# Convolution taps moved from VectorE to ScalarE (products) and GpSimd (sums)

### What is the reference?

```python
CONV_CH, CONV_KERNEL = 512, 31
def conformer_conv(val, gate, conv_w, conv_b, ln_g, ln_b, w_out):
    u = val * jax.nn.sigmoid(gate)
    y = lax.conv_general_dilated(u, conv_w[:, None, :], window_strides=(1,),
        padding=[(CONV_KERNEL - 1, 0)], feature_group_count=CONV_CH, ...) + conv_b
    mean = jnp.mean(y, axis=-1, keepdims=True)
    var = jnp.mean(jnp.square(y - mean), axis=-1, keepdims=True)
    return jax.nn.silu((y - mean) * lax.rsqrt(var + LN_EPS) * ln_g + ln_b) @ w_out
```

### Which lines change?

The four operations of a tap become ScalarE activations with a scale per partition. Tap 0 (with the bias) is written into `cy`, taps 1 to 30 into one of two buffers, `tap_out`. GpSimd adds each buffer, as one operation of 128x1024, to `cy`; ScalarE refills a buffer once GpSimd has added it. ScalarE does six taps before the level loop, two ahead of each of levels 2 to 5, two in each chunk, and the last seven after the first seven gates. The taps' calls on VectorE go; its 10 weight splits that stood between them come as 2 before and 8 after the normalisation of the recurrent output, and it waits for `cy_ready` before `yb_in`.

```diff
+        tap_out = [sq[:].rearrange("p k n -> p (k n)")[:, RT * SEQ * j:RT * SEQ * (j + 1)].rearrange(
+            "p (m n) -> p m n", n=SEQ) for j in range(2)]
...
         @block.gpsimd
...
+            for t in range(1, CK):
+                pool.wait_ge(tap_ready, RT * (t + 1))
+                if t > 1:
+                    pool.wait_ge(tap_added, t - 1)
+                g.tensor_tensor(cy, cy, tap_out[t % 2], ALU.add).then_inc(tap_added, 1)
+            pool.wait_ge(tap_added, CK - 1)
+            pool.sem_inc(cy_ready, 1)
...
         @block.scalar
...
+            tap = [0]
+            def taps(count):
+                for t in range(tap[0], tap[0] + count):
+                    if t > 2:
+                        act.wait_ge(tap_added, t - 2)
+                    for m in range(RT):
+                        u_ = U[:, m, META + t:META + t + SEQ]
+                        w_ = par[:, 128 + RT * t + m:129 + RT * t + m]
+                        if t == 0:
+                            ins = a.activation(cy[:, m, :], u_, ACT.Identity, scale=w_, bias=par[:, 256 + m:257 + m])
+                        else:
+                            ins = a.activation(tap_out[t % 2][:, m, :], u_, ACT.Copy, scale=w_)
+                        ins.then_inc(tap_ready, 1)
+                tap[0] += count
+            taps(6)
             for lv in range(1, LEVELS):
+                if lv > 1:
+                    taps(2)
                 for tt in range(3):
...
                 a.activation(Uc[p0:p0 + CH].rearrange("p h v -> p (h v)"), pb[p0:p0 + CH, :], ACT.Copy).then_inc(free(f"U_{c}"), 1)
+                taps(2)
...
                     a.activation(GAB[:, m, :], pb[:, 0:SEQ], ACT.Sigmoid).then_inc(free(f"gl{m}"), 1)
+                    if tap[0] < CK:
+                        taps(1)
...
         @block.vector
...
-            tap = [0]
-            def taps(count):
-                for t in range(tap[0], min(tap[0] + count, CK)):
-                    settle()
-                    for m in range(RT):
...
-                        if t == 0:
-                            mark(v.tensor_scalar(cy[:, m, :], u_, w_, pr(0, m), ALU.mult, ALU.add))
-                        else:
-                            mark(v.scalar_tensor_tensor(cy[:, m, :], u_, w_, cy[:, m, :], ALU.mult, ALU.add))
-                    if t == CK - 1:
-                        settle()
-                        dve.sem_inc(cy_ready, 1)
-                tap[0] += count
...
                     v.tensor_tensor(xx, xx, pb[0:n, :], ALU.subtract).then_inc(free(f"YX{lv}_{tt}"), 1)
-                    taps(1)
...
                 dve.sem_inc(st_ready, 1)
-                taps(1)
...
-            for j in range(11):
-                taps(1)
-                if j > 0:
-                    split_low()
+            split_low(2)
             dve.wait_ge(rs_ready, RS_AT["gn"])
...
             link(v.tensor_tensor(owk, owk, gg, ALU.mult))
+            split_low(8)
+            dve.wait_ge(cy_ready, 1)
             dve.sem_inc(yb_in, 1)
```

More of the change, by code:

```diff
@@ L451, in build @@
             "mt_ready", "yc_ready", "st_ready", "owk_ready", "osq_ready"))
+        tap_ready, tap_added = map(sem, ("tap_ready", "tap_added"))
         cy_ready, csq_ready, cin_ready, cin_sig, yb_in, mix_ready = map(sem, (
@@ L1294, in _ @@
             dve.sem_inc(zf_ready, 1)
-            tap = [0]
-            def taps(count):
-                for t in range(tap[0], min(tap[0] + count, CK)):
-                    settle()
-                    for m in range(RT):
-                        u_ = U[:, m, META + t:META + t + SEQ]
-                        w_ = par[:, 128 + RT * t + m:129 + RT * t + m]
-                        if t == 0:
-                            mark(v.tensor_scalar(cy[:, m, :], u_, w_, pr(0, m), ALU.mult, ALU.add))
-                        else:
-                            mark(v.scalar_tensor_tensor(cy[:, m, :], u_, w_, cy[:, m, :], ALU.mult, ALU.add))
-                    if t == CK - 1:
-                        settle()
-                        dve.sem_inc(cy_ready, 1)
-                tap[0] += count
             wait_out(dve, *[f"nat{s_}_{tt}" for tt in range(3) for s_ in range(3)])
```

### What does the profiler show before the change?

One profiled execution on the slowest core, in us unless ns is written; L12 is line 12 of the kernel. 1 busy time (PEld: TensorE's weight loads), 2 busy tenths in 40 slices (PEclk: granted clock), 3 DMA queues, 4 the chain that ended last, 5 costly groups with the idle time before them and its releaser, 6 DMA issues.

```text
span 1822.2 us, 25533 instructions
## 1 busy us (share of the span) xinstructions
PE 1401.3 (77%) x9511; PEld 1096.3 (60%) x9511; DVE 1255.6 (69%) x2214; ACT 584.9 (32%) x994; POOL 628.4 (34%) x634
## 2 busy tenths in 40 slices
PE   5989999986699997867889876266666666666665
PEld 4978999975699996767879876122222222222221
DVE  4556774476777446768767649997777878686655
ACT  3355663346366334531135333111111111111111
POOL 8000000010000000000000157777777777777775
PEclk9989999988799998988769888688888888888889
DMA  5521555534265552310024436999999999999997
GB/s 181 182 93 54 181 187 179 183 106 139 70 184 185 166 181 89 120 47 3 3 82 150 139 116 247 403 394 369 362 395 362 394 394 395 375 380 380 370 396 316
DMA packets 205973, 407.94 MB, mean 224 GB/s; under 512 B 10610, under 2 KB 136860, under 8 KB 205868
## 3 DMA queue, kind: packets, MB, share of 16 engines
q0 software_dynamic: 74096, 269.52, 38.5%
q1 hardware_dynamic: 131152, 136.39, 23.3%
q10 hardware_dynamic: 620, 0.68, 0.1%
HBM read 405.49 MB, written 1.05 MB: 223 GB/s over the span
## 4 chain that ended last, share of the span: by engine, by line
PE 49%; issue 16%; DVE 14%; DMA 9%; POOL 9%; ACT 3%; POOLq 0%; DVEq 0%; SPq 0%; ACTq 0%
PE bank L1682 12%; PE bank L1684 12%; PE bank L1683 12%; PE bank L2017 5%; POOL wring L668 4%; DMA sq<-in_expert_v_dram,eidx 4%; DMA wring<-in_expert_v_dram,eidx 3%; POOL arena L668 3%; PE bank L1876 2%; PE bank L1667 1%; POOL sq L668 1%; DVE w_a_low L1056 1%; DMA wring<-in_sb_w_qkv_dram 1%; DVE w_d_low L1056 1%; DMA arena<-in_expert_u_dram,eidx 1%
## 5 line engine op out<-in xcount | busy, mean ns | idle before, releaser
L1056 DVE TENSOR_TENSOR w_a_low<-wring,w_a_high 128x1024 fp32r<-128x1024 f32 x184 | 225.1, 1229 | 160.7 <-ACT w_a_high L728 159.3
L2017 PE MATMUL bank<-wring,arena 128*128 128x512 f32 x340 | 201.6, 734 | 151.4 <-DMA wring<-in_expert_v_dram,eidx 98.0
L658 POOL TENSOR_TENSOR w_d_low<-wring,w_d_high 128x1024 fp32r<-128x1024 f32 x16 | 38.9, 2434 | 670.2 <-ACT w_d_high L728 670.2
L728 ACT ACTIVATE w_a_high<-wring 128x1024 fp32r<-128x1024 f32 x184 | 193.2, 1055 | 206.0 <-PE bank L1684 203.2
L2017 PEld LDWEIGHTS bank<-wring,arena 128*128 128x128 f32 x340 | 72.8, 231 | 277.6 <-issue 186.6
L1682 PE MATMUL bank<-h_high,w_a_high 128*128 128x256 f32 x768 | 218.8, 285 | 13.8 <-DVE h_low L1064 13.3
L1553 DVE CUSTOM_DVE_ANT_0 arena<-wring,arena 128x1024 f32<-128x1024 f32 x135 | 165.5, 1226 | 79.5 <-DMA wring<-in_expert_u_dram,eidx 74.9
L1683 PE MATMUL bank<-h_low,w_a_high 128*128 128x256 f32 x768 | 218.4, 284 | 0.0
L1684 PE MATMUL bank<-h_high,w_a_low 128*128 128x256 f32 x768 | 218.0, 284 | 0.0
L995 ACT ACTIVATE arena<-ident,arena 128x128 f32<-128x128 f32 x182 | 67.3, 397 | 410.3 <-PE bank L2017 369.0
L1682 PEld LDWEIGHTS bank<-h_high,w_a_high 128*128 128x128 f32 x768 | 147.0, 191 | 15.6 <-issue 14.1
(11 more groups left out here) (363 smaller groups left out, 3552.2 us busy)
## 6 DMA issues: line engine op xcount, KB each, us to landing
wring<-in_mlp_w_dram SPq DMA_DIRECT2D x64, 1024.0 KB, 5.4
wring<-in_w_in_dram SPq DMA_DIRECT2D x19, 1024.0 KB, 5.1
wring<-in_sb_w_qkv_dram SPq DMA_DIRECT2D x12, 1024.0 KB, 6.6
wring<-in_rg_w_in_dram SPq DMA_DIRECT2D x8, 1024.0 KB, 5.8
wring<-in_w_q_dram SPq DMA_DIRECT2D x8, 1024.0 KB, 5.7
wring<-in_sb_w_o_dram SPq DMA_DIRECT2D x4, 1024.0 KB, 5.0
wring<-in_rg_w_o_dram SPq DMA_DIRECT2D x4, 1024.0 KB, 5.5
wring<-in_w_o_dram SPq DMA_DIRECT2D x4, 1024.0 KB, 5.4
```

The lines of the kernel that those rows point to most:

```text
L658: g.tensor_tensor(unit(n, 1), raw_unit(n), unit(n, 0).bitcast(F32), ALU.subtract).then_inc(w_split, 1)
L728: a.activation(unit(n, 0), raw_unit(n), ACT.Copy).then_inc(w_high, 1)
L1056: v.tensor_tensor(unit(n, 1), raw_unit(n), unit(n, 0).bitcast(F32), ALU.subtract).then_inc(w_split, 1)
L2017: last = mm(y_banks[tt][half][:, :], diag[:, n % DIAGS, :], grow(j)[:, 512 * half:512 * (half + 1)], start=False, stop=True, skip_group_ch ...
```

### What were the times without the change?

| | |
|---|---|
| median of 3 runs | 1826.23 us (1826.14 to 1832.36) |
| the profiled execution's own time | 1823.96 us |
| its span in the trace | 1822.2 us |
| TensorE matmul (PE) busy | 1401.3 us, 77% |
| VectorE (DVE) busy | 1255.6 us, 69% |
| ScalarE (ACT) busy | 584.9 us, 32% |
| GpSimd (POOL) busy | 628.4 us, 34% |
| level loop with taps | about 845 to 889 us |
| five chunks | about 889 to 927 us |
| gate projections | about 940 to 988 us |

### Faster or slower?

Slower: a run takes 0.55% more time than it did.

The changed kernel took 1837.17 us (median of 32 runs, 1829.03 to 1848.28) against 1826.18 us (median of 32 runs of the kernel before beside it). The ratio is 1.0055, 95% interval 1.0039 to 1.0071: slower by 7 to 13 us. The execution that was profiled took 1829.89 us, less than the median; the stage in which the time is lost lies well ahead of the end and is read from the trace there. The two profiled executions ended 5.9 us apart (1823.96 and 1829.89 us), the medians 11.0 us; what comes behind the mark was not taken apart. In what follows the traces are compared up to a mark: the start of GpSimd's first weight subtraction (`w_q`, just behind the changed stretch), 1041.31 us in the trace before and 1053.01 us in the trace after.

A forecast was written before the change was run, and what follows sets the result against it. Bound: TensorE's 8.8 us per level once VectorE drops its taps, and TensorE in the gates; 5.7 + 0.5 + 1, some 7 to 8 us saved, passed on to the end, gives 1818.5 us, 8 in 10 between 1811 and 1827.

The forecast's parts named there:

- VectorE sets the pace in the levels; without its taps TensorE's stops vanish, 5.7 us.: In the levels, 856 to 880 us: three TensorE stops of 1.63 us and two of 0.42 us vanish, 5.7 us.
- About 1.5 us from the chunks.: Five chunks behind the levels: about 0.5 us, plus about 1 us of the last chunk's tap of 1.67 us.
- What is added: a GpSimd add of 2.4 us per tap, done in time.: Levels onward: 128x1024 adds, 4.9 of 8.8 us per level, all 30 (73 us) done before sums are wanted near 970 us.
- TensorE is the limit in the gate stage, so the 11 taps that sat there give nothing.: Behind the chunks: TensorE busy 20.00 of 20 us from 950 to 970 us, so removing 11 taps saves nothing.
- The strongest way to slower: adds hold VectorE up ... 1840 us.: Adds take twice 2.4 us or hold VectorE; ScalarE waits for buffers; near 1840 us; slower by over 0.5%: 0.11.

### Why was the prediction wrong?

Forecast: 1818.5 us, range 1811 to 1827, with 0.11 for slower by over 0.5%. Measured: 1837.17 us, 0.55% slower. The main cause: GpSimd's adds hold up VectorE's operations on SBUF operands, those with two SBUF inputs above all. One that starts while an add runs ends only after it, whatever its own length: 0.68 us became up to 2.86 us. With the adds alone left out the kernel took 1815.6 us, 0.62% faster than before (0.38 to 0.86%); with them it is 0.55% slower. The difference to the kernel before, in traces from VectorE's first matrix operation ahead of the levels to GpSimd's first weight subtraction behind the changed stretch: +6.7 us ahead of the levels, −8.3 us in the levels, −1.6 us in the chunks, +13.7 us in the gates, −0.2 us after them, in sum +10.3 us.

- **"VectorE sets the pace in the levels; without its taps TensorE's stops vanish, 5.7 us."** Right in mechanism, mis-sized. TensorE ran 1151 matmuls without a stop, and the levels took 40.2 us in place of 48.5 us: 8.3 us. The stops that were summed lay between 856 and 880 us. What was left out lies in part behind them: from the last stop to the first copy behind the levels the kernel before took 6.4 us at a granted clock of 0.74, TensorE busy all the time, and the changed kernel 4.9 us at full clock. That is another 1.5 us; the last 1.1 us are spread over the levels and were not traced. The two windows, before and after (columns as in the stage table of the kernel before):

```profile
879.90:886.40 6.50, 6.46 (x137) 6.49 (x139) 6.25 (x15) 0.63 (x2) 0.00 (x0) 0.74 0.02 5
881.20:886.10 4.90, 4.90 (x144) 4.90 (x140) 2.05 (x3) 1.20 (x2) 0.00 (x0) 1.00 0.02 3
```

- **"About 1.5 us from the chunks."** 1.6 us was measured, but by luck: without the adds it is 4.3 us, and the adds take 2.7 us of it back, 2.2 us of that at the four weight splits behind the chunks (6.79 us in place of 4.63 us). Inside the chunks two operations were held as well (2.50 us in place of 0.43 us), but VectorE's next wait for TensorE was shorter by as much (2.05 us in place of 4.13 us), and the five chunks up to those splits lost only 0.3 us.
- **"What is added: a GpSimd add of 2.4 us per tap, done in time."** Here the sum failed. The add's own time was right (2.48 us mean, 74.3 us in all, the last one done before the sums were wanted), and it was booked as if it cost nothing to anybody else. VectorE's first matrix operations went from 0.68 us to as much as 2.86 us, and the levels started 6.7 us late; that alone gave most of the levels' gain back. In the gates the same hold cost 13.7 us.
- **"TensorE is the limit in the gate stage, so the 11 taps that sat there give nothing."** True of the kernel before, and of the changed one without adds (36.8 us both). What the prediction didn't ask is what the new order exposes: 8 weight splits now stand behind the normalisation of the recurrent output. It takes about 5 us when free and 15.8 us with adds beside it, so TensorE waited 10.9 us for a split and then ran at a granted clock of 0.53 for 6 us. With the splits put ahead of the normalisation, and all adds kept, the kernel took 1824.26 us (ratio 0.9986, 0.9966 to 1.0006). With only the last seven adds left out, and the order as changed, it took 1824.09 us (ratio 0.9985, 0.9962 to 1.0008). Either half of the cause, taken away, gives back the whole 13.7 us.
- **"The strongest way to slower: adds hold VectorE up ... 1840 us."** The way and the size were right (1837 us); its weight was not. ScalarE's wait for a free buffer, which the sentence joined to it, played no part: in the changed kernel ScalarE stood 3.0 us in it, all ahead of the levels, and then was idle for 10.87 us more before TensorE had a product for it to copy.

The profile before already showed the hold. VectorE and GpSimd near 1086 and 1094 us, before (timeline; `L658` is GpSimd's weight subtraction):

```profile
1085.59 2.42 POOL L658 TENSOR_TENSOR w_d_low<-wring,w_d_high 128x1024 fp32r<-128x1024 f32 x1 [1.34 <-ACT w_d_high L728]
...
1085.76 0.87 DVE L1488 MAX8 arena<-arena 128x8 f32<-128x128 f32 x4
...
1094.15 2.39 POOL L658 TENSOR_TENSOR w_d_low<-wring,w_d_high 128x1024 fp32r<-128x1024 f32 x1 [0.45 <-ACT w_d_high L728]
...
1094.20 2.38 DVE L1524 CAST arena<-bt 128x32 f32<-128x32 uint32 x1
1096.49 0.17 DVE L1525 CAST arena<-bt 128x32 f32<-128x32 uint32 x1
```

Two casts of the same shape stand one behind the other: the one that starts beside a GpSimd subtraction takes 2.38 us and ends with it, the other takes 0.17 us. Not every operation that reads SBUF alone is held: four `MAX8`, with one input each, ran in 0.87 us within another subtraction. Whoever asked the trace how VectorE's rows behave where GpSimd computes would have had the price of a hold. The Trainium skill states the rule on its page "SBUF — State Buffer", in "Who interferes with whom": a VectorE instruction with two inputs in SBUF contends with a GpSimd instruction that reads SBUF, the later one waits for the whole of the other, and one with at most one SBUF input (outside the two-port modes) doesn't contend. The traces agree: 2.86 us against 0.67 us for two SBUF inputs, 0.76 us for a pair of operations on PSUM beside the same adds, holds that shrink with the length of the add, and four `MAX8` with one SBUF input that were not held. The casts have one SBUF input too, and were held; whether they ran in a two-port mode no run shows.

### What carries over to other kernels?

In these traces work moved to GpSimd cost up to the time of its instruction at each VectorE operation with two SBUF inputs that met it (and at casts and `TENSOR_SCALAR` operations). Count the VectorE operations beside it on the critical path, not only GpSimd's own time, and look in the trace for a short VectorE row that is long beside a GpSimd row. If GpSimd must work there, try shorter instructions: with quarter-size adds the hold shrank from 2.0 to 0.4 us and the time to 1822.7 us, for 31 us more of GpSimd's otherwise idle time, though more operations were held. When an offload also reorders the old engine's queue, ask which operation feeds the bottleneck engine and what now stands ahead of it.

### What did the runs show of the hardware that was not expected?

- A `TENSOR_SCALAR` with one input tile in SBUF and two weights per partition was held like the two-input operations: 4 in 9.86 us beside adds, 4 in 1.38 us without. Why this one-input operation is held and `MAX8` is not, no run shows.
- The two engines take turns: in that stretch one VectorE operation ran per add. The adds wait as well: the two that stood beside VectorE operations of 128x1024 took 2.94 and 3.22 us, the three beside the small ones 2.34 to 2.36 us.
- TensorE's stop cost more than its length: 10.9 us of waiting became 13.7 us, the rest by the granted clock of 0.53 in the 6 us behind it (an estimate: 0.47 of 6 us is 2.8 us).
